# Delta rule: ten chunks of 104 rows become eight of 128, with the meta tokens solved apart

**Profile.** How to read it: one execution, slowest core, us unless ns; L and a number is a source line. 1 busy time by engine, 2 the same in 40 slices (tenths; PEclk the granted TensorE clock), 3 DMA queues, 4 the chain that set the end, 5 groups by cost and what they waited for, 6 DMA issues and landing times. The chain is left out here.

```text
span 3355.3 us, 78366 instructions
## 1 busy us (share of the span) xinstructions
PE 3079.0 (92%) x32898; PEld 2463.2 (73%) x32898; DVE 1620.7 (48%) x2935; ACT 911.4 (27%) x1882; POOL 605.2 (18%) x695
## 2 busy tenths in 40 slices
PE   8999999999979989999999968999997998999893
PEld 6877777777757779999888758888875885555441
DVE  3136666444455644221499846666543544321114
ACT  2022222222243122111254534444432111111112
POOL 1000000011100010000133254544531002222221
PEclk9999999999999999999999989999998997999996
DMA  4335458332246344333355431211025348999997
GB/s 133 100 114 170 151 184 284 117 91 83 75 167 242 101 126 129 97 100 95 114 188 185 145 108 39 71 46 59 22 102 193 104 172 361 422 423 419 416 417 279
DMA packets 310507, 574.05 MB, mean 171 GB/s; under 512 B 55513, under 2 KB 220226, under 8 KB 283486
## 3 DMA queue, kind: packets, MB, share of 16 engines
q1 hardware_dynamic: 255285, 435.25, 36.6%
q10 hardware_dynamic: 43680, 117.46, 9.6%
q0 software_dynamic: 11232, 16.82, 1.4%
HBM read 451.49 MB, written 140.03 MB: 176 GB/s over the span
## 5 line engine op out<-in xcount | busy, mean ns | idle before, releaser
L4484 PE MATMUL ex_bank_ps<-ex_opening_gate_up_sb,ex_xT_sb 128*64 128x256 f32 x2304 | 285.1, 404 | 25.4 <-DMA ex_opening_gate_up_sb<-in_w_up_e 24.0
L282 DVE CAST in_w_hi_sb<-in_w_sb 128x1024 fp32r<-128x1024 f32 x105 | 72.3, 688 | 432.3 <-PE in2n_bank_ps L291 207.6
L4484 PEld LDWEIGHTS ex_bank_ps<-ex_opening_gate_up_sb,ex_xT_sb 128*64 128x64 f32 x2304 | 172.4, 141 | 142.8 <-issue 30.7
L291 PE MATMUL in2n_bank_ps<-in_h_hi_sb,in_w_hi_sb 128*128 128x352 f32 (+3 forms) x696 | 229.1, 329 | 0.2 <-DVE in_h_lo_sb L597 0.2
L291 PE MATMUL in2n_bank_ps<-in_h_lo_sb,in_w_hi_sb 128*128 128x352 f32 (+3 forms) x696 | 224.1, 322 | 0.0
L291 PE MATMUL in2n_bank_ps<-in_h_hi_sb,in_w_lo_sb 128*128 128x352 f32 (+3 forms) x696 | 223.8, 322 | 0.0
L1555 POOL TENSOR_TENSOR scan_nt_and_one_sb<-scan_powers_sb,scan_masks_sb 128x128 f32<-128x128 f32 x80 | 36.7, 459 | 884.2 <-DVE scan_powers_sb L1420 884.2
L4735 DVE TENSOR_TENSOR ex_hidden_sb<-ex_silu_g_sb,ex_bank_ps 128x128 f32<-128x128 f32 x72 | 20.8, 288 | 358.0 <-ACT ex_silu_g_sb L4534 339.0
L2669 DVE SCALAR_TENSOR_TENSOR qkv_y_sb<-qkv_x_sb,qkv_taps_sb,qkv_y_sb 128x1040 f32<-128x1040 f32 x96 | 182.6, 1902 | 3.4
L291 PE MATMUL qkv_tile_bank_ps<-in_h_hi_sb,in_w_hi_sb 128*128 128x512 f32 x384 | 151.6, 395 | 6.4 <-PEq L174 3.4
L291 PE MATMUL prep_tile_bank_ps<-in_h_hi_sb,in_w_hi_sb 128*128 128x512 f32 x384 | 154.5, 402 | 2.8 <-PEq L174 2.8
(11 more groups left out here) (630 smaller groups left out, 7964.1 us busy)
## 6 DMA issues: line engine op xcount, KB each, us to landing
ex_opening_gate_up_sb<-in_w_gate_e SPq DMA_DIRECT2D x64, 1024.0 KB, 20.4
ex_opening_gate_up_sb<-in_w_up_e SPq DMA_DIRECT2D x64, 1024.0 KB, 29.3
in_w_sb<-in_w_in SPq DMA_DIRECT2D x118, 512.0 KB, 4.2
ex_w_down_sb<-in_w_down_e SPq DMA_DIRECT2D x42, 1024.0 KB, 29.5
scr_pT<-in_o_sb ACTq DMA_DIRECT2D x65, 512.0 KB, 3.1
ex_opening_down_sb<-in_w_down_e SPq DMA_DIRECT2D x22, 1024.0 KB, 29.5
scr_p2T<-in_o_sb ACTq DMA_DIRECT2D x28, 520.0 KB, 3.0
qkv_x_sb<-scr_p2T SPq DMA_DIRECT2D x8, 1560.0 KB, 8.6
```

Source lines behind the costliest of these rows:

```text
L282: dve.tensor_copy(self.w_hi[:, s, :, 0:width], w).then_inc(self.w_hi_rdy, 1)
L291: last = pe.matmul(self.psum(s, n)[:width, 0:m], w_[:, s, k, 0:width], h_[:, k, a:a + m], start=(k == 0 and z == 0), stop=(k == KT - 1 and ...
L4484: last = t.matmul(bank[m * BT:(m + 1) * BT, GU_B + b % 2, 0:2 * P], xT[:, s, k, at:at + BT], wgu[ws][:, :, k, m::M], start=(k == 0), stop= ...
```

**Starting point.**

| | before |
|---|---|
| three runs, median (lowest to highest) | 3364.72 us (3361.17 to 3369.14) |
| profiled execution, its own time | 3357.49 us |
| its span in the trace | 3355.3 us |
| TensorE busy in the span | 3079.0 us (92%) |
| VectorE / ScalarE / GpSimd busy | 1620.7 / 911.4 / 605.2 us |
| mean granted TensorE clock, share of full | 0.961 |

**Task.**

```python
# S_t = a_t S_{t-1}(I - b_t k_t k_t^T) + b_t k_t v_t^T,   o_t = S_t^T q_t ;   g = log a_t
g = jnp.cumsum(g.reshape(b, h, nc, CHUNK), axis=-1)
decay = jnp.where(lower, jnp.exp(jnp.where(lower, g[..., :, None] - g[..., None, :], 0.0)), 0.0)
a_mat = jnp.where(strict, jnp.einsum("bhncd,bhnsd->bhncs", k * beta[..., None], k) * decay, 0.0)
t_mat = lax.linalg.triangular_solve(eye + a_mat, eye, left_side=True, lower=True, unit_diagonal=True)
u = t_mat @ (v * beta);  w = t_mat @ (k * beta * exp(g))
qk = jnp.where(lower, jnp.einsum("bhncd,bhnsd->bhncs", q, k) * decay, 0.0)

def step(state, inp):                      # over the chunks
    v_new = u_c - w_c @ state
    o_c = (q_c * exp(g_c)) @ state + qk_c @ v_new
    state = state * dec_c + (k_c * exp(g_last - g_c)).T @ v_new
    return state, o_c

o_fwd = gated_delta_chunked(qp, kp, vp, pad(g_f), pad(beta_f))
o_bwd = flip(gated_delta_chunked(flip(qp), flip(kp), flip(vp), flip(pad(g_b)), flip(pad(beta_b))))
o = (o_fwd + o_bwd)[meta tokens dropped]
y_d = (rms_norm(o, out_norm_g) * silu(z)) @ w_delta
```

**Change tried.** The delta rule runs on the 1024 tokens alone, as eight chunks of 128; a head has 24 places, and the inversion has two units of four chunks where it had three. The forward direction's state behind the 16 meta tokens is solved once for all heads: four heads lie in blocks of 32 rows of one 128x128 matrix, two such groups; four rounds of squaring give each group's solution, and one masked product a group gives the first states. This program (`meta`) is laid beside head 0's inversion, and its operands come by nine small transfers on ScalarE's queue. The forward direction's first chunk so has a state, with its key-state and query-state products; the backward direction no longer visits the meta rows. The tables of places are new, with the rounds at regular places.

```diff
-    R, N, H = ROWS, LEN, HEADS
+    R, N, H = P, SEQ, HEADS
+    NCH, GROUPS = DCH, ((0, 4), (4, 4))
...
-        NU = 3
-        unit_at = (0, 4, 7, NCH)
+        NU = 2
+        unit_at = (0, 4, NCH)
...
-        NF = 3
-        fill = ([(0, c) for c in range(8)], [(1, c) for c in range(8)], [(d, c) for c in (8, 9) for d in dirs])
-        cross = (range(0, 8), range(8, NCH))
+        NF = 2
+        fill = [[(f, c) for c in range(NCH)] for f in range(NF)]
+        cross = (range(0, 4), range(4, NCH))
...
-        b_place = {('n', 0): 0, ('n', 1): 0, ('n', 2): 0, ('NT', 1, 0): 1, ('NT', 1, 1): 2, ('P', 1, 0): 3, ('NT', 1, 2): 0, ('P', 1, 1): 4, ('NT', 2, 0): 6, ('P', 1, 2): 8, ('NT', 2, 1): 4, ('P', 2, 0): 6, ('NT', 2, 2): 9, ('P', 2, 1): 0, ('NT', 3, 0): 10, ('P', 2, 2): 4, ('NT', 3, 1): 12, ('P', 3, 0): 13, ('NT', 3, 2): 13, ('P', 3, 1): 14, ('NT', 4, 0): 15, ('P', 3, 2): 16, ('NT', 4, 1): 16, ('P', 4, 0): 16, ('NT', 4, 2): 18, ('P', 4, 1): 19, ('NT', 5, 0): 14, ('P', 4, 2): 20, ('NT', 5, 1): 21, ('P', 5, 0): 18, ('NT', 5, 2): 22, ('P', 5, 1): 13, ('P', 5, 2): 23, ('pt', 0): 25, ('pt', 1): 24, ('ym', 0): 20, ('ym', 1): 27, ('w', 0): 14, ('w', 1): 28}
+        nt_place = dict(zip(powers, (1, 3, 5, 7, 9, 11, 13, 15, 17, 18)))
+        product_place = dict(zip(powers, (4, 6, 8, 10, 12, 14, 16, 18, 19, 20)))
+        b_place = {('n', 0): 0, ('n', 1): 0, ('pt', 0): 21, ('pt', 1): 21, ('ym', 0): 21, ('ym', 1): 22, ('w', 0): 22, ('w', 1): 23}
...
+        for w in powers:
+            b_place["NT", *w], b_place["P", *w] = nt_place[w], product_place[w]
+            take_place["NT", *w] = pool_place["NT", *w] = nt_place[w] + 1
+            sum_place["P", *w] = product_place[w] + 1
...
+        has_state = lambda k, d: k > 0 or d == 0
...
-            all_places(beside(invert(0), behind(start, prepare(1))))
+            all_places(beside(invert(0), behind(start, prepare(1)), meta()))
...
+        META_AT = (0, 3, 6, 9, 12, 15, 18)
...
             def recur(h, beside):
+                before = lambda k, d: S[:, (k - 1) % 2, d, :] if k else state0[:, h, :]
                 for k in range(NCH):
                     if k:
                         vr.wait(t, h, "S", k - 1, 1)
                         ar.wait(t, h, "U", k - 1)
-                        for d in dirs:
-                            pr.step(t.matmul(bank[:R, U_B, d * P:(d + 1) * P], kT[:, s3, tk(chunk(k, d))], S[:, (k - 1) % 2, d, :],
+                    else:
+                        ar.wait_turn(t, h)
+                        if h == 0:
+                            t.wait_ge(state_rdy, 2)
+                    for d in dirs:
+                        if has_state(k, d):
+                            pr.step(t.matmul(bank[:R, U_B, d * P:(d + 1) * P], kT[:, s3, tk(chunk(k, d))], before(k, d),
                                              start=True, stop=True), "KS", k, d)
                     beside(3 * k)
...
+            def meta():
+                yield META_AT[0]
+                va.wait(t, 0, *FILLS[-1], 1)
+                t.wait_ge(m_ld, n_meta)
+                for m, z in enumerate((vm, km)):
+                    for g in range(MG):
+                        at = (m * MG + g) * P
+                        t.transpose(bank[:, U_B, at:at + P], in_meta(z[:, :, :])[:, g, :], ident[:, :])
+                for g in range(MG):
+                    km_g = in_meta(km[:, :, :])[:, g, :]
+                    last = t.matmul(bank[:, DS_B, g * P:(g + 1) * P], km_g, km_g, start=True, stop=True)
+                last.then_inc(m_pe, 1)
+                yield META_AT[1]
+                t.wait_ge(m_dve, 2)
+                for g in range(MG):
+                    last = t.transpose(bank[:, DS_B, (MG + g) * P:(MG + g + 1) * P], m_pow[:, 0, 0, g, :], ident[:, :])
+                last.then_inc(m_pe, 1)
+                for r in range(4):
+                    yield META_AT[2 + r]
+                    t.wait_ge(m_act, 3 + r)
+                    t.wait_ge(m_dve, 2 + r)
+                    n_, nt_ = (m_pow[:, r % 2, x, :, :] for x in range(2))
+                    for g in range(MG):
+                        if r < 2:
+                            t.matmul(bank[:, O_B, g * P:(g + 1) * P], nt_[:, g, :], n_[:, g, :], start=True, stop=True)
+                        if r < 3:
+                            t.matmul(bank[:, O_B, (MG + g) * P:(MG + g + 1) * P], n_[:, g, :], nt_[:, g, :], start=True, stop=True)
+                    for g in range(MG):
+                        at = (r % 2 * MG + g) * P
+                        last = t.matmul(bank[:, U_B, at:at + P], nt_[:, g, :], m_w[:, g, :], start=True, stop=True)
+                    last.then_inc(m_pe, 1)
+                yield META_AT[6]
+                t.wait_ge(m_dve, 7)
+                for g, b in enumerate((U_B, DS_B)):
+                    last = t.matmul(bank[:, b, :], kdm[:, g, :], m_wide[:, g, :, :].rearrange("p b c -> p (b c)"), start=True, stop=True)
+                last.then_inc(m_pe, 1)
...
+            a_.dma_start(km[:, :, 0:N_META], by_head(kT_d)).then_inc(m_ld, 16)
+            a_.dma_start(vm[:, :, 0:N_META], by_head(vT_d)).then_inc(m_ld, 16)
```

More of the change, by code:

```diff
@@ L62 @@
 OUT_TILES = SEQ // P
+DCH = SEQ // P
 FOLD = LEN // 4 + 1
 FOLD_R = FOLD // 3
-GROUPS = ((0, 4), (4, 4), (8, 2))
 N_GRP = 8
@@ L2803, in beside @@
         gc = st.sb("gc", [HD, N])
[L2804 to L2808, removed]
+        tot = st.sb("tot", [HD, DCH])
+        totb = st.sb("totb", [P, HD, DCH])
+        etot = st.sb("etot", [P, HD, DCH])
+        tok = st.sb("tok", [P, HD, 6, DCH])
+        tmp = st.sb("tmp", [P, HD, 2, DCH])
+        meta = st.sb("meta", [HEADS, N_META, 3])
         cst = st.sem("cosines_loaded")
@@ L2898, in sync @@
             sp.dma_start(etot_d.rearrange("(a h) c -> a (h c)", a=1), etot[0:1, :, :].rearrange("p h c -> p (h c)")).then_inc(stored, 16)
+            sp.wait_ge(ac, 10)
+            sp.dma_start(meta_d, meta[:, :, :]).then_inc(stored, 16)
             sp.wait_ge(dv, 15)
@@ L2912, in tensor @@
                         t.wait_ge(sem, value)
-                        for m in range(NCH):
-                            at = n * (NCH * HD) + m * HD
-                            last = t.transpose(bank_of(use)[:ROWS, at:at + HD], src[:, m * ROWS:(m + 1) * ROWS], ident[:HD, :HD])
+                        for m in range(DCH):
+                            at = n * (DCH * HD) + m * HD
+                            last = t.transpose(bank_of(use)[:P, at:at + HD], src[:, N_META + m * P:N_META + (m + 1) * P], ident[:HD, :HD])
                         last.then_inc(pe, 1)
@@ L2951, in scalar @@
                     c.then(s.activation(etot[:, :, :], totb[:, :, :], ACT.Exp))
+                    g_meta = gc[0:HEADS, 0:N_META]
+                    c.then(s.activation(meta[:, :, 0], g_meta, ACT.Copy))
+                    c.then(s.activation(meta[:, :, 1], b[0:HEADS, 0:N_META], ACT.Copy, scale=-1.0))
+                    c.then(s.activation(meta[:, :, 2], g_meta, ACT.Exp, scale=-1.0, bias=gc[0:HEADS, N_META - 1:N_META]))
                 yield window[use]
@@ L3085, in load, with delta_scan @@
             self.load_decays(sp, 0, d)
-def delta_scan(nc, p2T, qT_d, kT_d, vT_d, opening, ydT, first_branch, first_gates, merged, next_raw):
-    R, N, H = ROWS, LEN, HEADS
+def delta_scan(nc, p2T, qT_d, kT_d, vT_d, opening, meta_d, meta_mask_d, own_block_d, ydT, first_branch, first_gates, merged, next_raw):
+    R, N, H = P, SEQ, HEADS
+    NCH, GROUPS = DCH, ((0, 4), (4, 4))
     CA = 64
@@ L3114, in delta_scan @@
         vT = st.sb("vT", [P, N])
+        MB_ROWS = 32
+        NB_META = P // MB_ROWS
+        MG = H // NB_META
+        m_pow = st.sb("meta_powers", [P, 2, 2, MG, P])
         GCT, BETA, NBETA, NEG, KDEC, EG = range(6)
@@ L3118, in delta_scan @@
         vtok = st.sb("vtok", [R, 3, NCH, P])
+        km = st.sb("meta_kT", [P, H, MB_ROWS])
+        vm = st.sb("meta_vT", [P, H, MB_ROWS])
+        meta_mask = st.sb("meta_mask", [P, P])
+        own_block = st.sb("own_block", [P, 2 * NB_META])
+        if nc.sbuf_base < MERGED_AT:
+            st.sb("room", [P, (MERGED_AT - nc.sbuf_base) // 4])
         behind_vtok = nc.sbuf_base
@@ L3129, in delta_scan @@
         ym = st.sb("ym", [P, NCH, CA])
+        gmr = st.sb("meta_gcr", [P, MG, P])
+        mcol = st.sb("meta_columns", [P, MG, 3])
+        dm = st.sb("meta_decay", [P, MG, P])
+        m_w = st.sb("meta_w", [P, MG, P])
+        kdm = st.sb("meta_k_decayed", [P, MG, P])
+        m_wide = st.sb("meta_w_wide", [P, MG, NB_META, P])
         pp = st.sb("p", [R, 2, 2, NCH, R])
@@ L3191, in delta_scan @@
         pp_zero = st.sem("p_zeroed")
-        nt_zero = st.sem("nt_zeroed")
-        q_zero = st.sem("meta_queries_zeroed")
+        m_zero = st.sem("meta_padding_zeroed")
+        m_ld = st.sem("meta_loaded")
+        m_pe = st.sem("meta_pe_step")
+        m_act = st.sem("meta_act_step")
+        m_dve = st.sem("meta_dve_step")
+        state_rdy = st.sem("first_state_ready")
```

(125 more changed lines are left out.)

137 lines of the change are left out of this document (61 added, 76 removed).

**Effect.** New time over old: 0.9872, so faster.

The change makes the kernel 1.3% faster: 3321.87 us median (3315.82 to 3330.53) against 3364.7, a ratio of 0.9872 (95% interval 0.9856 to 0.9888). That is 42.8 us, where 62 were forecast.

The account below looks back on a forecast made before the run. The prediction took TensorE to bound the delta rule. Its terms were -69 (seven heads), +14 (new waits), -9 (head 0's inversion) and +4 (meta), -60 us, 3305 us; it predicted 3303 us, 3270 to 3340 in 8 of 10 cases.

Parts of the forecast that it names:

- that share: Delta rule, seven heads with an inversion beside them: a fifth less TensorE work made once per chunk, 9.9 us a head.
- The products whose total of columns does not change: Delta rule: four rows of products going from 104 to 128 columns stay as dear, 48.0 us of the 360 us read.
- new waits: Delta rule's heads: with two units in flight where three were, 2 us a head, 14 us, given back.
- its allowance: The 2 us a head, 14 us over seven heads, put on for new waits.
- this risk: TensorE waits at each of 24 places, a head keeps 64.8 us, meta delays the first recurrence: 3375 us; slower 0.08.
- 9 us off: Opening, where head 0 is inverted: a fifth less TensorE work would be about 15 us, but latency leaves 9 us.
- 4 us on for meta: Opening: the meta tokens' chain of seven steps on three engines, beside head 0's inversion, adds 4 us.
- -69: Delta rule: 9.9 us less in each of seven heads that have an inversion beside them, 69 us.

**Why the prediction was right on the cause, and why a third of the gain was missing.**

**The cause is the one forecast.** The delta rule is bound by TensorE, and two chunks fewer take a fifth of its products away. With the products of ten chunks issued again in the changed kernel, and nothing else changed, TensorE has 1638 records a head where the change has 1315 and before 1642; a head takes 68.3 us, 6.4 more than in the change, and the kernel 3379.2 us, a ratio to before of 1.0022 (1.0009 to 1.0035), where the change has 0.9872. In that kernel, which keeps the new wait told next, the shorter chain of eight steps shows no gain of its own. The forecast put that share at 9.9 us a head, from a fifth of TensorE's busy time. In a trace at full clock (VectorE's last sum moved one place earlier) TensorE is busy for 277.06 us of 305, 52.1 us of a 57.4 us head, against 60.9 before: 8.8 us. The products whose total of columns does not change stayed at 8.6 us a head.

**The step that was mis-sized is what the new places give back.** I put 2 us a head on new waits, 14 us in all; measured, of 8.8 us less work a head only 3.0 came through, so they gave back 5.8. Heads fell from 64.9 to 61.9 us on the mean of the second to sixth, and the seven together by 27.4 us where 55 were forecast. The new table lets VectorE come to the sum of the inversion's last products only after the recurrence's right-hand sides and outputs; TensorE waits 2.4 us for it in every head, and behind that its granted clock falls to 1.2 GHz for some microseconds. Moving that one sum ahead of the recurrence's work on VectorE gave 57.4 us a head and 3295.4 us (ratio 0.9799, 0.9768 to 0.9831), and the seven heads 56.0 us less than before (447.2 to 391.2), close to the 55 forecast with its allowance (64.9 - 7.9 = 57.0 us a head). So 4.5 us a head were lost in this one wait. Filling the wait with unneeded products, which keeps the clock up, gave 59.8 us a head: of the 4.5 us at least 2.1 are the clock's and at most 2.4 the wait's.

The Trainium skill, "PSUM — Partial Sum Buffer", section "Engine vs sequencer instructions", states that VectorE's queue is strictly first in, first out; the trace agrees, with a sum at 2322.89 us whose products had been issued before 2320.65 us. The Trainium skill also describes, in "TensorE: Matmul & The Clock Gate", section "HAM oscillation — how this bites in real kernels", a loop in which TensorE waits for a transfer in every round and runs on at the lower clock each time. This case's runs agree, with a wait for VectorE in the transfer's place: 0.95 granted with the wait, 1.00 with it filled or removed.

I named this risk (two units in flight leave TensorE waiting), but took it to be spread over all places, and I priced no fall of the clock, which read 1.00 before. My first repair made the same mistake: moving the whole inversion earlier made the heads 67.2 us, with more products directly behind one another, each waiting for the sum of the one before (34.3 us of such waits in 305 us). How many units there are was not varied by itself.

**The meta tokens cost two to three times what I put.** I had 9 us off for head 0's shorter inversion and 4 us on for meta, a chain of seven steps. The opening runs from the first transpose of v to head 0's first product of the values. Without the meta solution and its transfers it takes 66.8 us, 8.1 less than before, so the 9 was near. With them it takes 78.3 us in the change's trace and 75.0 in that of the kernel with the wait filled, whose opening is the same; before has 74.9. So they cost 8 to 11.5 us there, and of the whole kernel 13 us by the medians or 20 by the ratios (0.9813 without them, 0.9872 with). What the 4 us left out is TensorE's work: it is busy for 59.0 us of the opening in the change's trace, for 56.2 in the other and for 47.8 without the meta solution. I had also read a stretch that is more than the opening: of the 100 us with 78.8 us of work, 35.6 already belong to head 0's recurrence, and the opening before has 58.5 us of work in 74.9.

**One gain was not in the sum.** From the last head's first product of the values to the stage's end it takes 72.1 us instead of 85.9. That head has eight steps instead of ten, its first Fourier product starts 14.8 instead of 20.5 us in, and TensorE's granted clock there was 0.78 over the first 8.3 us and 0.50 over the next 10 before, and 1.00 over the first 13.2 us in the change. Which share is which was not tried.

**The sum.** Forecast: -69 + 14 - 9 + 4 = -60. By the traces: seven heads -27.4, opening +3.4, last head -13.8, together -37.8; the medians say -42.8. The missed wait (419.8 - 391.2 = 28.6 us over the seven heads) and the opening (8 us) are more than the whole miss, and the unforeseen 13.8 us made up for part of them. The +3.4 is that of one trace; the second trace of the same opening would have +0.1.

**What to carry to other kernels.**

When a busy engine's work shrinks, look in the order of the engines beside it for the results that it needs next: an instruction that stands behind one which waits for later work costs the whole wait, and a wait that other work covered before may now be bare. Here one number in a table of places was worth 26 us, more than half of what the whole change brought. Price a short wait on TensorE with the clock that may fall behind it, and see whether the clock holds by filling the wait with products that nobody reads.

**What was not expected of the hardware.**

TensorE's clock fell once a head although it was busy for 4.10 of the 6 us before and its longest wait was 2.4 us; adding 3.2 us of products to each head kept it at 1.00 and made the heads 2.1 us shorter (the kernel's ratio is 0.9836 against 0.9872). The two 64 KB transfers made of 64-byte pieces (the meta tokens' k and v) took 5.0 and 8.4 us to land, as long as the 512 KB loads of whole rows issued around them (4.6 us for v to 9.4 us for z).
